# Up projections of two feed-forwards as two-by-two block products with seven multiplications

## The edit

In units 1 to 10 of feed-forwards 2 and 3, the tokens (2 x 256), the 1024 inputs (2 x 512) and the outputs (256 of `a`, 256 of `b`) are each halved, and the product of the blocks is computed from seven products instead of eight. GpSimd makes four sums of activation blocks once per feed-forward, and four sums of weight blocks in every unit. A product is one piece of 128x1024 weights against 256 tokens. The results are put together in three PSUM banks and by ScalarE's copies and VectorE's additions. The weights of the modulation terms no longer come through the ring of units but, term by term, through two buffers of their own.

```diff
+SEVEN_FFN = (1, 2)
+PRODUCTS = ["X1", "Y5", "X6", "Y3", "X7", "Z2", "X4"]
+BLOCK_AT = {"X1": 0, "Y5": 1, "X6": 4, "Y3": 3, "X7": 0, "Z2": 2, "X4": 1}
...
+        def plan_seven(i, u, w_up):
+            base = turn[0]
+            turn[0] = (base + 3) % 8
+            for name in PRODUCTS:
+                plan_bank(("up", i, u, name), (base + "XYZ".index(name[0])) % 8)
+                plan_piece(("up", i, u, name), ("up", i, u, name))
+            unit(("up", i, u), seven_blocks(w_up, u * QUAD, DFF + u * QUAD), ("sem", "lo_done", splits[0]))
+            for m, j in ada_after.get((i, u - 1), []):
+                plan_terms(m, j)
+                plan_bank(("ada", m, j))
...
+        x_raw = hid[:, 14:22]
+        s_raw = [hid[:, 6 + 2 * n:8 + 2 * n].rearrange("p a (b n) -> p (a b) n", b=2) for n in range(4)]
+        S_HI = {5: s_own[:, 0], 6: s_own[:, 2], 3: s4_hi[:, :, :], 7: x_hi[:, 0:4, QUAD:S], 1: x_hi[:, 0:4, 0:QUAD],
+                2: x_hi[:, 4:8, 0:QUAD], 4: x_hi[:, 4:8, QUAD:S]}
+        S_LO = {5: s_own[:, 1], 6: s_own[:, 3], 3: s4_lo[:, :, :], 7: x_lo[:, 0:4, QUAD:S], 1: x_lo[:, 0:4, 0:QUAD],
+                2: x_lo[:, 4:8, 0:QUAD], 4: x_lo[:, 4:8, QUAD:S]}
+        S_ORDER = (5, 6, 3, 7)
+        t_extra = arena[:, 27648:28672]
+        term_ring = ftmp[:, 6:8]
...
+            def seven_sums(i):
+                norm_n = {1: 3, 2: 5}[i]
+                s_done = 4 * SEVEN_FFN.index(i)
+                def s_sum(n, a, b, op):
+                    g.tensor_tensor(s_raw[n], a, b, op).then_inc(s["s_added"], 1)
+                def s_wait(n):
+                    pool.wait_ge(s["s_added"], s_done + n)
+                def t_sum(u, name, out, a, b):
+                    slot = arrived(pool, ("up", i, u), (0,) if name == "Y5" else (1,))
+                    g.tensor_tensor(t_block(slot, out), t_block(slot, a), t_block(slot, b), ALU.subtract).then_inc(s["t_added"], 1)
+                def t_first(u):
+                    t_sum(u, "Y5", 1, 1, 0)
+                    if u >= 2:
+                        pool.wait_ge(s["lo_done"], split_at[("up", i, u - 1, "X6")] + 1)
+                        pool.wait_ge(s["t_added"], t_count(i, u - 1, "X4"))
+                    elif SEVEN_FFN.index(i):
+                        pool.wait_ge(s["lo_done"], split_at[("up", i - 1, FFN_UNITS - 1, "X6")] + 1)
+                def t_second(u):
+                    pool.wait_ge(s["t_added"], t_count(i, u, "Y5"))
+                    t_sum(u, "X6", 4, 3, 1)
+                for kt in range(KT):
+                    evacuated(pool, ("xT", norm_n, kt))
+                a11, a21, a12, a22 = x_raw[:, 0:4, 0:QUAD], x_raw[:, 0:4, QUAD:S], x_raw[:, 4:8, 0:QUAD], x_raw[:, 4:8, QUAD:S]
+                s_sum(0, a21, a22, ALU.add)
+                t_first(1)
+                s_wait(1)
+                s_sum(1, s_raw[0], a11, ALU.subtract)
+                t_second(1)
+                s_wait(2)
+                s_sum(2, a12, s_raw[1], ALU.subtract)
+                s_sum(3, a11, a21, ALU.subtract)
+                for u in range(1, FFN_UNITS):
+                    pool.wait_ge(s["lo_done"], split_at[("up", i, u, "X1")] + 1)
+                    pool.wait_ge(s["t_added"], t_count(i, u, "X6"))
+                    t_sum(u, "X7", 0, 4, 0)
+                    pool.wait_ge(s["lo_done"], split_at[("up", i, u, "Y5")] + 1)
+                    t_sum(u, "X4", 1, 2, 4)
+                    if u + 1 < FFN_UNITS:
+                        t_first(u + 1)
+                        t_second(u + 1)
...
+            def bank_out(i, u, name, j):
+                if (u, name) == (1, "X1"):
+                    for q in range(2):
+                        evacuated(act, ("up", i, 0, 2 + q))
+                if name == "X6" and u >= 2:
+                    act.wait_ge(s["hid_made"], made_before(i, u) - 1)
+                p = filled(act, ("up", i, u, name))
+                a.activation(result(u, j), p, ACT.Copy).then_inc(free(("up", i, u, name)), 1)
...
+            def silu_low(i, u):
+                evacuated(act, ("up", i, u, "Z2"))
+                a.activation(result(u, 0), result(u, 0), ACT.Silu).then_inc(s["hid_gate"], 1)
+            def silu_high(i, u):
+                if u >= 2:
+                    act.wait_ge(s["hid_made"], made_before(i, u))
+                p = filled(act, ("up", i, u, "X4"))
+                a.activation(result(u, 3), p, ACT.Silu).then_inc(free(("up", i, u, "X4")), 1)
+            def seven_high(i, u, name):
+                if name in ("X1", "Y3"):
+                    arrived(act, ("up", i, u), (0 if name == "X1" else 1,))
+                if name == "Z2":
+                    arrived(act, ("up", i, u), (1,))
+                if name in ("Y5", "X6", "X7", "X4"):
+                    act.wait_ge(s["t_added"], t_count(i, u, name))
+                high(("up", i, u, name), t_block(ring[:, unit_at[("up", i, u)][0]], BLOCK_AT[name]))
...
+                for u in range(1, FFN_UNITS):
+                    for name in PRODUCTS:
+                        seven_high(i, u, name)
+                        if name == "Y5" and u == 1:
+                            up_first(i, 0)
+                            s_high(i, 3)
+                        elif name == "Y5":
+                            silu_low(i, u - 1)
+                            silu_high(i, u - 1)
+                        elif name == "X6":
+                            bank_out(i, u, "X1", 0)
+                        elif name == "Y3":
+                            bank_out(i, u, "Y5", 1)
+                        elif name == "X7":
+                            bank_out(i, u, "X6", 2)
...
+            def s_low(i, n):
+                which = S_ORDER[n]
+                dve.wait_ge(s["s_hi"], 4 * SEVEN_FFN.index(i) + n + 1)
+                v.tensor_tensor(S_LO[which], s_raw[n], S_HI[which].bitcast(F32), ALU.subtract).then_inc(s["s_split"], 1)
+            def bank_added(i, u, name, held, j):
+                p = filled(dve, ("up", i, u, name))
+                evacuated(dve, ("up", i, u, held))
+                v.tensor_tensor(result(u, j), p, result(u, j), ALU.add).then_inc(free(("up", i, u, name)), 1)
...
+            def hid_low_half(i, u):
+                dve.wait_ge(s["hid_gate"], 2 * FFN_UNITS + made_before(i, u) // 2 + 1)
+                evacuated(dve, ("up", i, u, "Y3"))
+                v.tensor_tensor(hid_half(u, 0), both(result(u, 0)), both(result(u, 2)), ALU.mult).then_inc(s["hid_made"], 1)
+            def hid_high_half(i, u):
+                evacuated(dve, ("up", i, u, "X4"))
+                evacuated(dve, ("up", i, u, "X7"))
+                v.tensor_tensor(hid_half(u, 1), both(result(u, 3)), both(result(u, 1)), ALU.mult).then_inc(s["hid_made"], 1)
...
+                    for n, name in enumerate(PRODUCTS):
+                        low(("up", i, u, name), t_block(ring[:, unit_at[("up", i, u)][0]], BLOCK_AT[name]))
+                        if name == "X1" and u > 1:
+                            bank_added(i, u - 1, "Z2", "X1", 0)
+                        if name == "Y5" and u == 1:
+                            s_low(i, 3)
+                            up_gated(i, 0)
+                        if name == "Y5" and u > 1:
+                            hid_low_half(i, u - 1)
+                        if name == "X6" and u > 1:
+                            hid_high_half(i, u - 1)
+                        if name == "Z2":
+                            bank_added(i, u, "Y3", "X6", 2)
+                        if name == "X4":
+                            bank_added(i, u, "X7", "Y5", 1)
+                        for mj in ada_after.get((i, u), []):
+                            ada_term(*mj, n)
+                            if n == 6:
+                                ada_term(*mj, 7)
+                    for mj in ada_after.get((i, u - 2), []):
+                        ada_out(*mj)
             def ffn(i):
+                last = FFN_UNITS - 1
...
+            def seven_products(i, u):
+                for name in PRODUCTS:
+                    key, n = ("up", i, u, name), int(name[1])
+                    piece = split_at[key]
+                    pe.wait_ge(s["lo_done"], piece + 1)
+                    if n in S_ORDER:
+                        pe.wait_ge(s["s_split"], 4 * SEVEN_FFN.index(i) + S_ORDER.index(n) + 1)
+                    b = open_bank(key)
+                    wh, wl = [w[:, piece % 2].rearrange("p (k n) -> p k n", k=4) for w in (w_hi, w_lo)]
+                    for f in range(2):
+                        c = slice(f * P, (f + 1) * P)
+                        o = b[:, f * QUAD:(f + 1) * QUAD]
+                        for k in range(4):
+                            first = name in ("X1", "Y5", "Z2") and (f, k) == (0, 0)
+                            mm(o, wh[:, k, c], S_HI[n][:, k], start=first, stop=False, skip_group_check=True)
+                            mm(o, wh[:, k, c], S_LO[n][:, k], start=False, stop=False, skip_group_check=True)
```

(194 more changed lines are left out.)

3 lines of the change are left out of this document (2 added, 1 removed).

## The program it belongs to

```python
def swiglu(h, w_in, w_out):
    a, b = jnp.split(h @ w_in, 2, axis=-1)      # h: 512 x 1024, w_in: 1024 x 5632
    return (jax.nn.silu(a) * b) @ w_out

for layer in range(2):
    ...
    shift, scale, gate = jnp.split(mods[2 * layer + 1], 3, axis=-1)
    h = modulate(x, norm_ffn[layer], shift, scale)
    x = x + gate[:, None, :] * swiglu(h, ffn_w_in[layer], ffn_w_out[layer])
```

## The kernel as it stood

| what | value |
| --- | --- |
| time, median of 3 runs | 2086.82 us (2085.31 to 2087.82) |
| span of the profiled execution | 2084.2 us |
| TensorE busy | 2045.1 us, 98% |
| VectorE busy | 1266.7 us, 61% |
| ScalarE busy | 800.3 us, 38% |
| GpSimd busy | 90.1 us, 4% |
| share of TensorE in the chain that ended last | 89% |
| the three lines of the up projections of all feed-forwards in that chain | 12%, 11%, 12% |
| ScalarE's high part of one 128x1024 piece | 1.06 us |
| one term of the modulation sums on VectorE, 128x512 (line 1633) | 0.75 us |

### Its profile

The page is one execution under the profiler, slowest core; times in us unless marked ns, Lnnn a source line. Parts: engine busy times, 40 slices in busy tenths (PEclk is TensorE's granted clock), DMA queues, the critical chain, the costliest instruction groups (busy, mean ns, idle before and its releaser), DMA issues.

```text
span 2084.2 us, 31280 instructions
## 1 busy us (share of the span) xinstructions
PE 2045.1 (98%) x12277; PEld 1682.4 (81%) x12277; DVE 1266.7 (61%) x2207; ACT 800.3 (38%) x1464; POOL 90.1 (4%) x108
## 2 busy tenths in 40 slices
PE   8999999999999999999999999999999999999999
PEld 7688688888888887788888888889976788888887
DVE  5578667777745449756555545676877755322455
ACT  4324643333424552244222232343556743222222
POOL 1024100000000002000000000001001100000000
PEclk9999999999999999999999999999999999999999
DMA  6221025655442232203655644323300025233321
GB/s 213 81 81 62 21 91 183 201 182 167 158 149 94 89 102 64 82 21 105 208 183 166 199 160 162 132 71 94 126 2 2 2 81 182 86 97 101 101 91 51
DMA packets 146702, 231.52 MB, mean 111 GB/s; under 512 B 7325, under 2 KB 83709, under 8 KB 146557
## 3 DMA queue, kind: packets, MB, share of 16 engines
q1 hardware_dynamic: 144300, 224.05, 33.1%
q0 software_dynamic: 864, 3.15, 0.4%
q10 hardware_dynamic: 1392, 2.33, 0.3%
HBM read 227.41 MB, written 2.10 MB: 110 GB/s over the span
## 4 chain that ended last, share of the span: by engine, by line
PE 89%; DVE 6%; ACT 2%; issue 2%; DMA 0%; POOL 0%; DVEq 0%; SPq 0%; ACTq 0%
PE ps L2486 12%; PE ps L2488 12%; PE ps L2487 11%; PE ps L2514 5%; PE ps L2438 4%; PE ps L2740 4%; PE ps L2516 4%; PE ps L2515 4%; PE ps L2440 4%; PE ps L2439 4%; PE ps L2738 4%; PE ps L2813 3%; PE ps L2573 2%; PE ps L2529 2%; PE ps L2547 2%
## 5 line engine op out<-in xcount | busy, mean ns | idle before, releaser
L1693 DVE TENSOR_TENSOR w_lo<-ring,w_hi 128x1024 fp32r<-128x1024 f32 (+4 forms) x362 | 376.8, 1044 | 634.8 <-ACT w_hi L1040 632.8
L1040 ACT ACTIVATE w_hi<-ring 128x1024 fp32r<-128x1024 f32 (+4 forms) x362 | 328.8, 912 | 917.4 <-PE ps L2488 466.8
L2486 PE MATMUL ps<-x_hi,w_hi 128*128 128x512 f32 x1056 | 415.9, 394 | 0.0
L2488 PE MATMUL ps<-x_hi,w_lo 128*128 128x512 f32 x1056 | 411.2, 389 | 0.0
L2487 PE MATMUL ps<-x_lo,w_hi 128*128 128x512 f32 x1056 | 410.8, 389 | 0.0
L2487 PEld LDWEIGHTS ps<-x_lo,w_hi 128*128 128x128 f32 x1056 | 198.3, 188 | 42.4 <-issue 1.9
L2486 PEld LDWEIGHTS ps<-x_hi,w_hi 128*128 128x128 f32 x1056 | 198.3, 188 | 42.3 <-issue 1.9
L2488 PEld LDWEIGHTS ps<-x_hi,w_lo 128*128 128x128 f32 x1056 | 198.2, 188 | 41.9
L2514 PE MATMUL ps<-w_hi,x_hi 128*128 128x512 f32 x480 | 187.6, 391 | 2.1 <-DVE x_hi L1775 2.1
L2516 PE MATMUL ps<-w_hi,x_hi 128*128 128x512 f32 x480 | 186.8, 389 | 0.0
L2515 PE MATMUL ps<-w_lo,x_hi 128*128 128x512 f32 x480 | 186.7, 389 | 0.0
(11 more groups left out here) (355 smaller groups left out, 3032.9 us busy)
## 6 DMA issues: line engine op xcount, KB each, us to landing
ring<-in_ada_w SPq DMA_DIRECT2D x48, 1024.0 KB, 5.1
ring<-in_ffn_w_in SPq DMA_DIRECT2D x88, 512.0 KB, 4.6
ring<-in_w_up SPq DMA_DIRECT2D x44, 512.0 KB, 4.8
ring<-in_ffn_w_out SPq DMA_DIRECT2D x20, 1024.0 KB, 4.9
ring<-in_hgrn_w_in SPq DMA_DIRECT2D x16, 1024.0 KB, 5.2
ring<-in_w_in SPq DMA_DIRECT2D x12, 1024.0 KB, 5.0
ring<-in_w_down SPq DMA_DIRECT2D x10, 1024.0 KB, 4.9
ring<-in_kv_ada_w SPq DMA_DIRECT2D x8, 1024.0 KB, 5.2
```

What stands on the lines that cost most here:

```text
L1040: a.activation(to[:, n % depth, 0:src.shape[-1]], src, ACT.Copy).then_inc(s["hi_done"], 1)
L1693: v.tensor_tensor(to[:, n % depth, 0:width], src, hi[:, n % depth, 0:width].bitcast(F32), ALU.subtract).then_inc(s["lo_done"], 1)
L2486: mm(bs[j], wh[:, k, c], x_hi[:, 2 * q + k], start=first, stop=False)
L2488: ins = mm(bs[j], wl[:, k, c], x_hi[:, 2 * q + k], start=False, stop=last)
```

## Timing with the edit

Change in run time: +7.5%.

The changed kernel takes 2241.01 us (median of 4 runs, 2239.31 to 2245.78) against 2086.86 us (median of 4 runs): 1.0747 times as long, 95% interval 1.0732 to 1.0762, or 154 us more. The direction was forecast, the size was not: 2241 us lies far above the range.

What follows compares the result with a forecast made beforehand. The prediction took TensorE to set the time in the up projections. It set 22 us gained there against 70 us of VectorE split stalls, 48 us slower in all: 2135 us, with a range of 2090 to 2172 us.

Steps and rivals of the forecast that it cites:

- TensorE's gain: Up projections: 256-column multiplications at 0.123 us make a unit 20.7 us, 1.1 us less, 22 us over 20 changed units.
- That a sum holds a split: VectorE's splits read two SBUF operands, so a GpSimd sum in flight can hold one up to 2.4 us.
- Its size in the changed units: Three or four stalls of 0.5 to 1.3 us a unit, more in feed-forward 2; 70 us in all.
- VectorE to be full: Feed-forward 2: modulation terms of 0.75 us each fill VectorE, so stalls exceed the about 3 us a unit.
- The total: Whole kernel: 70 us of stalls against 22 us gained, 48 us slower, 2135 us; chance of slower 0.83.

## Afterwards

### Why the prediction was right in direction and wrong in size

The main cause of the 154 us is that VectorE's instructions wait while GpSimd reads SBUF for the new sums: with the sums cut to one column and all else kept, the kernel took 2138.0 us against 2241.0, 103 us less. The second cause is the wait of VectorE for the modulation terms, whose loads the change put behind the next unit's weights: with the short sums kept, the first two term loads put ahead of the weights and all later ones taken out, the time fell by a further 56 us, to 2081.7 us, 0.25% below the kernel before.

- **TensorE's gain: right for TensorE's own work, not for the time.** I put a multiplication of 256 columns at 0.123 us, a unit at 20.7 us against 21.76, and the gain at 22 us. Undisturbed ones lie 0.119 us apart, and a unit without sums or terms took 20.61 us. With both causes removed, TensorE was busy for 23.5 us less in the two changed stages than before (466.5 us against 489.9). But it then also stood idle for 17.8 us where it had not been idle at all, chiefly 7.1 us for a bank at the start of the second unit of feed-forward 2, 6.1 us for banks in the 20 changed units, 3.1 us for a split in feed-forward 3. So only 5 us of the time were left. These waits were not in my sum, and no run took them away.
- **That a sum holds a split: right.** The evidence ahead, in the kernel before, was a product of two SBUF operands that took 1.78 us beside GpSimd and 0.68 us alone. After the change a split took up to 3.45 us beside a sum, 1.23 us alone. With fills of similar length in place of the sums, which only write, splits stayed at 1.23 us and the kernel at 2138.6 us, so it is the reading. The Trainium skill, on the page "SBUF — State Buffer", section "Who interferes with whom", says that a VectorE instruction with two SBUF inputs contends with a GpSimd instruction that reads SBUF and not with one that only writes it; this case's runs agree (3.45 against 1.23 us).
- **Its size in the changed units: near, in part by luck.** I put the stalls at about 3 us a unit, more in feed-forward 2, 70 us in all. With the sums cut to one column, the ten changed units of feed-forward 3 took 42 us less together and those of feed-forward 2 took 37 us less: 79 us. In units 3 to 9 of feed-forward 3, which have no modulation terms, it was 25.9 against 20.8 us, 5.1 a unit and not 3. Two things were left out there. After a wait of TensorE of 3.05 us the granted clock stood at 0.50, the level of 1.2 GHz, and 24 multiplications took some 4.3 us and not 2.9. And the gated product, also of two SBUF operands, was held 2.2 us ahead of a split, so that the delays added up. In feed-forward 2, where I expected more, the sums cost less, 3.7 us a unit.
- **The first unit of each feed-forward: put at nothing.** My sum counted the 20 changed units alone. But the sums of activations run while VectorE splits the activations, and casts took 2.62 us for 0.42. The first unit took 35.3 us in feed-forward 3 and 21.9 us with short sums; in feed-forward 2, 43.3 and 29.1 us. That is 28 us in all. The cast has one SBUF operand, and I had thought of two operands only.
- **The loads of the modulation terms: put at nothing, the largest term left out.** For feed-forward 2 I expected VectorE to be full. It was, in part, idle: 57.5 us in ten waits, nine of them there, for the first term of a unit, which lands behind 2 MB of weights. The diff showed the order of the issues, and I gave it no price. The Trainium skill, on the page "DMA: Bandwidth & Descriptors", section "Queues, rings and completion order", says that each DMA engine takes the descriptors of one issuing queue in order; the trace agrees (7.5 us to land behind the weights, 2.7 us in the median). With the first two of a unit's eight terms issued ahead of the weights, the kernel gained 35 us although the sums still ran.
- **The total.** I set 70 us of loss against 22 us of gain, 48 us slower. Measured, against the kernel freed of both causes, the loss is 159 us (2241.0 less 2081.7), of which 103 are the sums' and 56 the terms', and the gain is 5 us (the 79 and 28 us above, from the profiled executions, make 106 for the sums' 103). The step that failed is the list of costs: it held the stalls of the changed units, and neither the first units (28 us) nor the term loads (56 us) nor the idle time of TensorE that took most of the gain (17.8 us).

The two kernels' traces also part the sums' cost into waits and clock. With the sums cut to one column, TensorE's idle time in the two stages fell by 73 us, from 131.6 to 58.4, and its busy time by 33 us, from 515.2 to 482.2, as the granted clock rose from 0.88 and 0.93 to 0.94 and 0.98.

### What to carry to other kernels

Before work is moved to an idle GpSimd, look for VectorE instructions with two SBUF operands, and fast casts, that would run beside it: there the idle engine is not free, and the price is up to about the sum's duration (a split took 2.2 us more beside a sum of 2.4 us), against the slack of the buffer that VectorE fills. When loads are taken out of one order of issue and put into another, ask for each what is issued just ahead of it and how long that takes to land. A stall of TensorE of 3 us costs more than itself, as the stretch behind it may run at half the clock.

### What the runs showed of the hardware

- A cast of one 128x512 block, SBUF to SBUF, took 0.42 us alone and 2.62 us beside a sum on GpSimd; beside fills it took 0.53 to 1.01 us, while differences of two SBUF operands beside the same fills stayed at 0.69 us.
- GpSimd's own sum was held up as well: a sum of 1,024 elements took 2.39 us with no VectorE instruction of two SBUF operands and no cast beside it, and up to 3.39 us with them.
- After TensorE had been idle for 3.05 us, its multiplications lay 0.213 us apart in a stretch of which all was granted 0.50, against 0.119 us ahead of the wait.
